# Moving the steps of neighbourhood attention to other slots, and its value-window copies from GpSimd's queue to SyncE's

## What was changed

It sets new slots for the steps of the eight pairs. The scores start at new slots (NA0); the transposes come 6 slots after them instead of 9, the output matmuls 9 after them instead of 13 (17 for the fifth pair). On ScalarE the exponential stands at the slot of the scores instead of one later. The value-window copies move from GpSimd's queue, at the slot behind the end of v0 and v1, to SyncE's, which also issues the weight loads, one slot later.

| pair | scores before | after | transposes before | after | output before | after |
|---|---|---|---|---|---|---|
| 1 | 104 | 109 | 113 | 115 | 117 | 118 |
| 2 | 115 | 121 | 124 | 127 | 128 | 130 |
| 3 | 126 | 133 | 135 | 139 | 139 | 142 |
| 4 | 137 | 145 | 146 | 151 | 150 | 154 |
| 5 | 150 | 151 | 159 | 157 | 167 | 160 |
| 6 | 166 | 170 | 175 | 176 | 179 | 179 |
| 7 | 177 | 179 | 186 | 185 | 190 | 188 |
| 8 | 187 | 188 | 196 | 194 | 200 | 197 |

```diff
-        NA0 = [E("v0") + i for i in (-7, 4, 15, 26)] + [E("v1") + i for i in (-9, 7, 18, 28)]
-        NA_N, NA_T = 4, 9
-        NA_O = [NA0[i] + (17 if i == 4 else 13) for i in range(8)]
+        NA0 = [E("v0") - 2 + 12 * i for i in range(4)] + [E("v1") + i for i in (-8, 11, 20, 29)]
+        NA_N, NA_T, NA_O = 4, 6, 9
@@ na_parts (TensorE's order)
-            return sorted(t + [(NA_O[i], "o", i) for i in range(8)])
+            return sorted(t + [(NA0[i] + NA_O, "o", i) for i in range(8)])
@@ ScalarE, na_side
-                parts = [(NA0[i] + 1, "e", i) for i in range(8)] + [(NA0[i] + NA_T, "tc", i) for i in range(8)] + [(NA0[i] + NA_N, "n", i) for i in range(8)]
-                for slot, part, pr in sorted(parts + [(NA_O[i], "y", i) for i in range(8)]):
+                parts = [(NA0[i], "e", i) for i in range(8)] + [(NA0[i] + NA_T, "tc", i) for i in range(8)] + [(NA0[i] + NA_N, "n", i) for i in range(8)]
+                for slot, part, pr in sorted(parts + [(NA0[i] + NA_O, "y", i) for i in range(8)]):
@@ GpSimd
-            def window_side():
-                for n in range(2):
-                    yield E(f"v{n}") + 1
-                    ...
-            sides = [Side(g) for g in (root_side(), window_side(), qm_side(), bias_side(), x_side())]
+            sides = [Side(g) for g in (root_side(), qm_side(), bias_side(), x_side())]
@@ SyncE
+            def window_side():
+
+                for n in range(2):
+                    yield E(f"v{n}") + 2
+                    q.wait_ge(v_e, n + 1)
+                    q.wait_ge(*((u_d, 2), (u_t, 4))[n])
+                    v, w = V1[:, :, n * 512:(n + 1) * 512], SG[2 + n]
+                    e.dma_start(w[0:96, 0], v[32:128, 0]).then_inc(d_vw[n], 16)
+                    e.dma_start(w[96:128, 0], v[0:32, 1]).then_inc(d_vw[n], 16)
+                    e.dma_start(w[0:32, 1], v[96:128, 0]).then_inc(d_vw[n], 16)
+                    e.dma_start(w[32:128, 1], v[0:96, 1]).then_inc(d_vw[n], 16)
-            sides = [Side(g) for g in (x_side(), gain_side(), ...
+            sides = [Side(g) for g in (x_side(), window_side(), gain_side(), ...
```

More of the change, by code:

```diff
@@ L2490, in sync @@
             e.dma_start(vec("pre_mlp_g", 0, NVEC - 16), d["vec"][:, 16:NVEC]).then_inc(d_vec, 16)
-            sides = [Side(g) for g in (x_side(), gain_side(), gq_side(), turn_side(), row_side(), x2_side(), spill_side(), y_side(), out_side(), store_side())]
+            sides = [Side(g) for g in (x_side(), window_side(), gain_side(), gq_side(), turn_side(), row_side(), x2_side(), spill_side(), y_side(), out_side(), store_side())]
             for slot, units in slots_and_splits():
```

## The program it belongs to

```python
def neighbourhood_attention_group(q, k, v, rpb):
    ...
    s = jnp.einsum("brwhd,brkvhd->bhrwkv", qg, k_rows,
                   preferred_element_type=jnp.float32) * (NA_HEAD_DIM ** -0.5)
    s = jnp.where(col_mask[:, None, :], s + bias, NEG_INF)
    p = jax.nn.softmax(s.reshape(B, NA_HEADS, rows, GRID_W, kr * GRID_W), axis=-1)
    p = p.reshape(s.shape).astype(v.dtype)
    o = jnp.einsum("bhrwkv,brkvhd->brwhd", p, v_rows)
    return o.reshape(B, T, NA_WIDTH)

def first_block(...):
        h = rms_norm(x, pre_mix_g[l])
        proj = h @ w_in[l]
        a, gate, q, k, v = jnp.split(proj, splits, axis=-1)
        yc = conformer_conv_group(a, gate, w_dw[l], b_dw[l], conv_ln_g[l], conv_ln_b[l])
        ya = neighbourhood_attention_group(q, k, v, rpb[l])
        mix = jnp.concatenate([yc, ya], axis=-1) @ w_out[l]
        x = x + rms_norm(mix, post_mix_g[l])
        ...
```

## The kernel as it stood

| | |
|---|---|
| median of three runs | 2127.97 us (2127.74 to 2128.17) |
| the profiled execution's own time | 2127.97 us |
| span of the trace | 2126.1 us |
| granted TensorE clock | 0.999 of full speed (2.4 GHz) |
| TensorE busy | 2110.0 us, 99% of the span |
| VectorE, ScalarE, GpSimd busy | 67%, 52%, 3% |
| chain that ended last | TensorE 89%, VectorE 6% |
| DMA | 439.94 MB, 207 GB/s on average |

### Profiler output for the unedited kernel

The page is one execution under the profiler, slowest core; times in us unless marked ns, Lnnn a source line. Parts: engine busy times, 40 slices in busy tenths (PEclk is TensorE's granted clock), DMA queues, the critical chain, the costliest instruction groups (busy, mean ns, idle before and its releaser), DMA issues.

```text
span 2126.1 us, 27015 instructions
## 1 busy us (share of the span) xinstructions
PE 2110.0 (99%) x9588; PEld 1747.0 (82%) x9588; DVE 1418.5 (67%) x1944; ACT 1097.5 (52%) x1519; POOL 58.4 (3%) x70
## 2 busy tenths in 40 slices
PE   9999999999999999999999999999999999999999
PEld 7888877888888888888787888888888888888887
DVE  5999868665665665656777646666445876766764
ACT  6545666554444444444575545554444665564452
POOL 0011000000000000000000000000000010000000
PEclk9999999999999999999999999999999999999999
DMA  8565555776776776766566765656666775666985
GB/s 318 183 212 184 163 192 170 233 212 204 225 210 189 217 199 208 216 188 218 169 201 207 248 193 180 197 183 210 202 203 204 213 222 161 189 181 203 347 256 164
DMA packets 198772, 439.94 MB, mean 207 GB/s; under 512 B 93928, under 2 KB 94320, under 8 KB 198384
## 3 DMA queue, kind: packets, MB, share of 16 engines
q1 hardware_dynamic: 196608, 431.79, 65.0%
q0 software_dynamic: 1744, 6.29, 0.9%
q10 hardware_dynamic: 288, 0.14, 0.0%
HBM read 407.21 MB, written 10.49 MB: 196 GB/s over the span
## 4 chain that ended last, share of the span: by engine, by line
PE 89%; DVE 6%; issue 2%; ACT 2%; DMA 1%; POOL 0%; ACTq 0%; DVEq 0%; SPq 0%
PE g L650 28%; PE g L652 28%; PE g L651 28%; DVE arena L1555 3%; DVE wlo L1485 1%; ACT whi L915 1%; PE s L629 0%; PE s L826 0%; PE s L825 0%; DMA raw<-in_w_in 0%; DVE ta_lo L1662 0%; PE s L733 0%; PE s L833 0%; ACT arena L995 0%; DVE arena L1846 0%
## 5 line engine op out<-in xcount | busy, mean ns | idle before, releaser
L1485 DVE TENSOR_TENSOR wlo<-raw,whi 128x1024 fp32r<-128x1024 f32 x732 | 888.4, 1221 | 525.1 <-ACT whi L915 523.4
L915 ACT ACTIVATE whi<-raw 128x1024 fp32r<-128x1024 f32 x732 | 768.7, 1057 | 685.9 <-PE g L652 616.0
L650 PE MATMUL g<-whi,ta_hi 128*128 128x512 f32 x1920 | 758.2, 395 | 5.1 <-DVE wlo L1485 1.4
L652 PE MATMUL g<-whi,ta_lo 128*128 128x512 f32 x1920 | 748.5, 390 | 0.0
L651 PE MATMUL g<-wlo,ta_hi 128*128 128x512 f32 x1920 | 747.8, 389 | 0.0
L650 PEld LDWEIGHTS g<-whi,ta_hi 128*128 128x128 f32 x1920 | 361.0, 188 | 81.5 <-issue 6.0
L652 PEld LDWEIGHTS g<-whi,ta_lo 128*128 128x128 f32 x1920 | 360.7, 188 | 76.3
L651 PEld LDWEIGHTS g<-wlo,ta_hi 128*128 128x128 f32 x1920 | 361.2, 188 | 72.4
L650 PE MATMUL g<-whi,tb_hi 128*128 128x512 f32 x1008 | 396.5, 393 | 0.8 <-ACT arena L1093 0.8
L652 PE MATMUL g<-whi,tb_lo 128*128 128x512 f32 x1008 | 393.0, 390 | 0.0
L651 PE MATMUL g<-wlo,tb_hi 128*128 128x512 f32 x1008 | 392.8, 390 | 0.0
(11 more groups left out here) (239 smaller groups left out, 964.0 us busy)
## 6 DMA issues: line engine op xcount, KB each, us to landing
raw<-in_w_in SPq DMA_DIRECT2D x318, 512.0 KB, 4.2
raw<-in_w_up SPq DMA_DIRECT2D x128, 512.0 KB, 4.2
raw<-in_w_down SPq DMA_DIRECT2D x128, 512.0 KB, 4.2
raw<-in_w_out SPq DMA_DIRECT2D x64, 512.0 KB, 4.3
raw<-in_w_a SPq DMA_DIRECT2D x32, 512.0 KB, 4.3
raw<-in_w_b SPq DMA_DIRECT2D x32, 512.0 KB, 5.8
raw<-in_w_ukv SPq DMA_DIRECT2D x16, 512.0 KB, 3.7
raw<-in_w_uq SPq DMA_DIRECT2D x12, 512.0 KB, 3.7
```

The source lines that it names most:

```text
L650: e.matmul(o, xh, wh, start=first, stop=False)
L652: ins = e.matmul(o, xl, wh, start=False, stop=last)
L915: e.activation(whi[u % RING][:, 0:n], raw[u % RAW][:, 0:n], ACT.Copy).then_inc(s_hi, 1)
L1485: e.tensor_tensor(l, r, h.bitcast(F32), ALU.subtract).then_inc(s_lo, 1)
```

## Timing with the edit

Run time went up by 1.1%.

The changed kernel takes 2151.07 us (2150.26 to 2152.31, four runs) against 2128.01 us before: ratio 1.0109, interval 1.0092 to 1.0127, slower by 23 us. The prediction said 2134.5 us.

What follows compares the result with a forecast made beforehand. The prediction took TensorE, working in program order, to bound this stretch. It summed 2128 + 7.5 (fifth pair's output) + 1 (transposes) - 2 (counted back) = 2134.5 us, range 2129.5 to 2139.5.

Steps and rivals of the forecast that it cites:

- The fifth pair's output: Output matmuls one dense slot after v1's last matmul: TensorE stands from 245.6 to 253 us for window copies, 7.5 us.
- a wait costs its length: TensorE works in program order, so a wait put into its queue was said to cost its full length.
- The transposes: Six slots behind the scores, at 9.0 us against 9.2 us for scaled probabilities: some tenths per pair, about 1 us in all.
- The 2 us counted back: TensorE's one wait of 2.5 us may shrink as layer norm work is no longer interleaved with a pair: 2 us gained.
- The copies' move off GpSimd's queue: GpSimd loses eight issues, which TensorE did not wait for; no term of its own in the sum.

## Looking back

### Why the prediction was wrong

**What the 23 us are.** TensorE's waits between 100 and 340 us grew from 5.7 to 24.0 us, and its busy time by 5.4 us. The change puts two steps in places where an engine that works in program order stands. The fifth pair's output matmuls stand one slot behind v1's last matmul, before the shifted copies of v1 can have landed; with that one step put back to slot 167 the kernel took 2140.25 us instead of 2151.07, 10.8 us less. ScalarE's exponential stands at the slot of the scores, ahead of a weight split that it could have done while VectorE found the maximum; with that put back too the kernel took 2128.88 us, 11.4 us less again and not measurably slower than the kernel before (ratio 1.0006, 0.9996 to 1.0015). The two were undone one on top of the other; the exponential alone was not put back in the full change. Some of the 11.4 us may be clock: TensorE's waits fell by 9.8 us between the two profiles.

**The fifth pair's output: right in mechanism, too small.** The prediction had TensorE stand 7.5 us, since the copies come behind ScalarE's split, VectorE's low part and a weight load. The trace shows that order: the first copy is issued 2.6 us after the dense slot ended, as the prediction had it, and the wait is 9.1 us. Part of the gap is a slip in its sum: from the end of the weight load at 248.2 us, four issues of 0.3 us and 5 us of landing make 254.4 us and not 253, a wait of 8.8 us. In the trace the issues were longer, 0.54 to 0.59 us each and 2.4 us in all, and the landing shorter, 4.0 us behind the last of them. Left out was the clock: the prediction said that a wait costs its length, but the clock fell to the 1.2 GHz level in this one, and the work behind it took 5.83 us where the like took 3.15 us in the kernel before. The Trainium skill (TensorE: Matmul & The Clock Gate, HAM oscillation) describes this, a wait for a DMA behind which the next matmuls run at the low clock; the trace agrees, with 0.50 and 0.53 granted in the two windows of 5 us from 260 to 270 us.

**The transposes: this step failed.** The prediction said that the steps other than the fifth pair's output move little, and gave the transposes about 1 us in all. They waited 8.9 us, in seven of the eight pairs. It took the time from scores to the end of the scaled probabilities, 9.2 us, from the fifth pair of the kernel before and set it against a new distance of 9.0 us, as if that time would stay. It priced the closer transposes and not the earlier exponential, though both are in the change. The exponential can't start before VectorE's maximum, so at the earlier slot it only waits longer in ScalarE's queue, 3.94 us for the first pair, with the split behind it. That delays VectorE's low part and so the reciprocal: scaling began 9.24 us after the scores, against 7.67 us with the exponential put back. With it put back the first pair's scaled probabilities were ready 8.95 us after the scores, just inside the 9.0 us, and the transposes' seven waits (9.7 us, with the fifth output already late) became one of 1.8 us. A wait of 1.9 us of the fourth pair's output, for ScalarE's copy of its transposes behind the fifth pair's exponential, went as well.

With the old, long distances and the early exponential the kernel still took 2138.68 us, partly for ScalarE's late evacuation of q1 (3.8 us) and partly for a bank that this arrangement made the fifth pair wait for (4.9 us). In its trace the evacuation stands behind a scaling that waited 3.24 us for VectorE's reciprocal; that the early exponential causes it is read from this trace, and not shown by a run of its own.

**The 2 us counted back did not come.** The prediction counted 2 us back for the one wait of 2.5 us for a scaling in the kernel before, the sixth pair's. It shrank to 1.31 us, but an evacuation of the output projection took its place, 2.7 us against 0.8 us. That wait is 2.7 to 2.9 us in every run with the new slots of the scores and at most 0.8 us in every run with the old ones.

**The copies' move off GpSimd's queue: right to count nothing for it alone.** Alone in the kernel before it gave 2127.83 us, ratio 1.0006 (0.9997 to 1.0015). Inside the change, undoing it shortened the wait of the fifth pair from 9.1 to 7.4 us; the medians fell by 1.7 us (2149.38 against 2151.07), which is not clear of noise.

**The closer transposes.** At the old slots of the scores, with nothing else changed, they cost 4.7 us (2132.07 us, ratio 1.0024, 1.0014 to 1.0033), most of it in the sixth pair, whose wait beside the layer norm's work grew from 2.5 to 6.6 us. At the new slots, with the exponential back and the fifth output late, the same distance costs nothing that can be measured.

### What to carry to other kernels

In a queue that runs in program order, price every step that moves, also one that moves by one slot to an engine that is half idle: ask what it waits for there, and what ready work stands behind it. Before a consumer is brought closer, add up the whole chain from its source (evacuation, the queue's earlier entries, issue, landing) for the tightest instance, not for the typical one. A number read from the old schedule holds only for the old order of the engines that make it.

### What the runs showed of the hardware

A copy of 64 or 192 KB inside SBUF took 0.54 to 0.65 us to issue on SyncE's queue (four of them 2.4 us), where a single weight load of 512 KB took 0.33 us; on GpSimd's queue the copies took 0.50 to 0.53 us each. For v1's copies the median time from issue to landing was 4.0 us (64 KB) and 4.3 us (192 KB) from SyncE in the changed kernel, and 5.0 and 5.2 us from GpSimd in the kernel before.

The granted clock stayed at 1.00 from 160 to 255 us of the changed kernel, through seven waits of 0.75 to 1.9 us, and fell in the long wait behind them. It fell again, to 0.70 and 0.62 in the two windows of 5 us from 295 to 305 us, where TensorE had waited 2.65 us and, soon after, 1.31 us. Such waits did not always bring it down: with the fifth pair's output back at slot 167, waits of 2.77 and 2.05 us in the same place, up to 288 us, left it at 1.00 in every window of 5 us from 275 to 300 us.
